# Filling the relative-bias tiles from rows in on-chip memory

## What was changed

The tensor in device memory is gone, and so is the store to it. SyncE waits until ScalarE has copied the rows. Where it had put one transfer with two heads behind an item of the stream, it now puts two with one head each: every one reads its 64 windows from one partition of `frow` and writes 64 partitions of a `stage` tile. There are twelve of them. The bytes that they bring to the tiles are those of before. ScalarE (before `k1sq`) and VectorE (before `V1`) now wait until all twelve have landed, since their tiles take the room of `frow`; a separate wait ahead of the masking is dropped.

```diff
@@ -363,7 +363,6 @@
         return a.rearrange("p (s c) i -> p s c i", s=2)
 
     ps = nc.alloc_psum_tensor("ps", [P, 8, 512], F32)
-    f_dram = nc.dram_tensor("toeplitz_rows", (NG * AH, TSUM), F32)
     late_row = arow[:].rearrange("p a w -> p (a w)")
     late_turned = ps[:, 6, :].rearrange("p (c g r) -> p g c r", c=4, g=4)[:, :, :, 0]
     turned_pair = ps[:, 6, :].rearrange("p (c s i) -> p s c i", c=4, s=2)
@@ -378,7 +377,6 @@
         if_landed = sem("if_landed")
         landed = [sem(f"place{k}_landed") for k in range(len(wraw))]
         end_landed = sem("end_landed")
-        frow_stored = sem("frow_stored")
         stage_landed = sem("stage_landed")
         out_stored = sem("out_stored")
         w_hi = sem("w_hi")
@@ -603,12 +601,13 @@
                     sp.dma_start(wraw[q][:, half:], stream[n, :, half:]).then_inc(end_landed, 16)
                 if STAGES <= n < STAGES + 6:
                     if n == STAGES:
-                        sp.wait_ge(frow_stored, 16)
+                        sp.wait_ge(frow_copied, 1)
                     g, h = divmod(n - STAGES, 2)
-                    src = bass.AP(tensor=f_dram.ap().tensor, offset=(g * AH + h) * TSUM + TO[g],
-                                  ap=[[T_STEP[g], OWN], [2 * TSUM, 2], [1, T_KEYS[g]]])
                     stage = (stage0, stage1, stage2)[g]
-                    sp.dma_start(stage[h * OWN:(h + 1) * OWN], src).then_inc(stage_landed, 16)
+                    for a in range(2):
+                        src = bass.AP(tensor=frow[:].tensor, offset=(g * AH + 2 * a + h) * TSUM + TO[g],
+                                      ap=[[TSUM, 1], [T_STEP[g], OWN], [1, T_KEYS[g]]])
+                        sp.dma_start(stage[h * OWN:(h + 1) * OWN, a, :], src).then_inc(stage_landed, 16)
             sp.wait_ge(out_ready, 1)
             sp.dma_start(out, obuf[:]).then_inc(out_stored, 16)
             sp.wait_ge(out_stored, 16)
@@ -673,8 +672,6 @@
                 w = min(512, TSUM - c0)
                 last = A.copy(frow[:, c0:c0 + w], ps[0:NG * AH, b, 0:w])
             last.then_inc(frow_copied, 1)
-            act.wait_ge(frow_copied, 1)
-            act.dma_start(f_dram.ap(), frow[:]).then_inc(frow_stored, 16)
             act.wait_ge(if_landed, 16)
             act.wait_ge(if_zeroed, 1)
             A.copy(ifhi[:, :, 0:MLH], if_raw[:, :, 0:MLH])
@@ -750,7 +747,7 @@
             A.activation(em4, em4, ACT.Exp).then_inc(em_exp, 1)
 
             block_done(act, "k1")
-            act.wait_ge(frow_stored, 16)
+            act.wait_ge(stage_landed, 16 * 12)
             for h in range(AH):
                 last = A.activation(k1sq[:, h, :], ps[:, BANKS["k1"], h * DH:(h + 1) * DH], ACT.Square,
                                     accum_out=ss1[:, h:h + 1])
@@ -1047,7 +1044,7 @@
             dve.wait_ge(k1_rstd, 1)
             V.tensor_tensor(k1s[:], ps[:, BANKS["k1"], :].rearrange("p (h d) -> p h d", d=DH),
                             ss1.unsqueeze(2).to_broadcast([P, AH, DH]), ALU.mult).then_inc(k1_scaled, 1)
-            dve.wait_ge(frow_stored, 16)
+            dve.wait_ge(stage_landed, 16 * 12)
             block_done(dve, "v1")
             V.tensor_copy(V1[:], ps[:, BANKS["v1"], :]).then_inc(v1_copied, 1)
             V.tensor_scalar(bd[:], own_M.unsqueeze(1).to_broadcast([MLH, MLH, OWN]), -1.0, None,
@@ -1076,7 +1073,6 @@
                                    in1=qs[:].rearrange("p h i -> p (h i)"), op0=ALU.mult,
                                    op1=ALU.mult).then_inc(head_normed, 1)
 
-            dve.wait_ge(stage_landed, 16 * 6)
             V.tensor_tensor(stage0[:, :, 0:8], stage0[:, :, 0:8], neg8.unsqueeze(1).to_broadcast([P, 2, 8]), ALU.add)
             V.tensor_tensor(stage1[:, :, 0:1], stage1[:, :, 0:1], neg8[:, 3:4].unsqueeze(1).to_broadcast([P, 2, 1]),
                             ALU.add).then_inc(stage_ready, 1)
```

## The computation

```python
i = jnp.arange(ATT_BLOCK)[:, None]
j = jnp.arange(2 * ATT_BLOCK)[None, :]
delta = ATT_BLOCK + i - j
valid = (delta >= 0) & (delta <= n_look) & (key_idx >= 0)
bucket = _t5_bucket(jnp.maximum(delta, 0) * dilation)
bias = bias_table[bucket].astype(jnp.float32).transpose(2, 0, 1)
s = jnp.einsum('brhnqd,brhnkd->brhnqk', qb, kb) * (dh ** -0.5) + bias[None, None, :, None]
s = jnp.where(valid[None, None, None], s, -jnp.inf)
```

```python
u = _rms_norm(x, norm1_g[l]) * (1 + scale1) + shift1
proj = u @ w_in[l]
# attention on 3 x 4 heads, mLSTM on 8 heads, both from proj
y = (g_att * y_att + g_ml * y_ml) @ w_out[l]
x = x + gate1 * y
u2 = _rms_norm(x, norm2_g[l]) * (1 + scale2) + shift2
hdn = jnp.square(jax.nn.relu(u2 @ w_ff1[l]))
x = x + gate2 * (hdn @ w_ff2[l])
```

## Baseline

| | before |
|---|---|
| time, median of 3 | 353.44 us |
| profiled execution, its own time | 352.38 us |
| its span, slowest core (core 5) | 350.7 us |
| spans of the eight cores | 347.5 to 350.7 us |
| PE busy | 322.5 us (92%) |
| DVE busy | 155.6 us (44%) |
| ACT busy | 89.3 us (25%) |
| DMA queue of SyncE (q1) | 16848 packets, 112.38 MB, 95.8% of 16 engines |
| HBM read, written | 112.36 MB, 0.33 MB |

### One profiled run, no edit

The page is one execution under the profiler, slowest core; times in us unless marked ns, Lnnn a source line. Parts: engine busy times, 40 slices in busy tenths (PEclk is TensorE's granted clock), DMA queues, the critical chain, the costliest instruction groups (busy, mean ns, idle before and its releaser), DMA issues.

```text
span 350.7 us, 4405 instructions; the slowest of 8 cores (347.5 to 350.7 us)
## 1 busy us (share of the span) xinstructions
PE 322.5 (92%) x1797; PEld 183.3 (52%) x1797; DVE 155.6 (44%) x278; ACT 89.3 (25%) x172; POOL 12.1 (3%) x13
## 2 busy tenths in 40 slices
PE   4869999999999999989999999999793999999975
PEld 0437878776568733654477879862231333333311
DVE  4346565885988644488345526242206011010102
ACT  2543332415257631543212412020301000000000
POOL 0100000200000120022000000000000000000000
PEclk9989999999999999999999999999988788888888
DMA  7999999999999999999999999999999999999980
GB/s 202 292 337 348 340 346 335 271 327 334 333 333 344 335 352 336 346 335 347 343 336 298 344 315 334 337 342 351 345 348 340 339 351 315 332 335 340 353 263 34
DMA packets 17080, 112.97 MB, mean 322 GB/s; under 512 B 2167, under 2 KB 2679, under 8 KB 3876
## 3 DMA queue, kind: packets, MB, share of 16 engines
q1 hardware_dynamic: 16848, 112.38, 95.8%
q10 hardware_dynamic: 212, 0.32, 0.3%
HBM read 112.36 MB, written 0.33 MB: 321 GB/s over the span
## 4 chain that ended last, share of the span: by engine, by line
PE 77%; DMA 15%; DVE 3%; ACT 2%; issue 2%; SPq 1%; DVEq 0%; ACTq 0%
PE ps L1372 25%; DMA wraw<-in_stream 15%; PE ps L1322 11%; PE ps L1323 9%; PE ps L1324 9%; PE ps L1402 3%; PE ps L1308 2%; PE ps L1284 2%; PE ps L1413 2%; PE ps L1538 2%; PE ps L1601 1%; PE ps L1557 1%; PE ps L1496 1%; PE ps L1383 1%; PE ps L1559 1%
## 5 line engine op out<-in xcount | busy, mean ns | idle before, releaser
L954 DVE COPY ybuf<-ps 128x512 f32<-128x512 f32 x13 | 9.0, 690 | 70.4 <-PE ps L1372 69.1
L1322 PE MATMUL ps<-uhi,wparts 128*128 128x512 f32 (+1 forms) x96 | 36.3, 378 | 3.0 <-DVE ulo L925 3.0
L1372 PE MATMUL ps<-wraw,hdn 128*64 128x512 f32 x128 | 35.7, 704 | 2.5 <-DMA wraw<-in_stream 2.5
L1372 PE MATMUL ps<-wraw,ust 128*64 128x512 f32 x160 | 37.0, 596 | 0.0
L1372 PE MATMUL ps<-wraw,u 128*64 128x512 f32 x128 | 35.4, 717 | 1.7 <-issue 1.7
L1323 PE MATMUL ps<-ulo,wparts 128*128 128x512 f32 (+1 forms) x96 | 34.2, 357 | 0.0
L1324 PE MATMUL ps<-uhi,wparts 128*128 128x512 f32 (+1 forms) x96 | 34.2, 356 | 0.0
L876 DVE TENSOR_TENSOR wparts<-wraw,wparts 128x512 fp32r<-128x512 f32 x40 | 28.1, 731 | 6.5 <-ACT wparts L659 6.3
L659 ACT CAST wparts<-wraw 128x512 fp32r<-128x512 f32 x40 | 23.2, 618 | 25.2 <-DMA wraw<-in_stream 17.0
L1322 PEld LDWEIGHTS ps<-uhi,wparts 128*128 128x128 f32 x96 | 18.1, 189 | 14.4 <-issue 10.9
L1372 PEld LDWEIGHTS ps<-wraw,u 128*64 128x64 f32 x128 | 10.8, 161 | 24.1 <-issue 24.1
(11 more groups left out here) (281 smaller groups left out, 483.0 us busy)
## 6 DMA issues: line engine op xcount, KB each, us to landing
wraw<-in_stream SPq DMA_DIRECT2D x103, 1024.0 KB, 22.7
xT<-in_xT SPq DMA_DIRECT2D x4, 512.0 KB, 8.3
wraw<-in_stream SPq DMA_DIRECT2D x2, 512.0 KB, 28.8
stage<-toeplitz_rows SPq DMA_DIRECT2D x2, 256.0 KB, 24.4
out_own<-xown SPq DMA_DIRECT2D x1, 256.0 KB, 2.0
cst<-in_cst SPq DMA_DIRECT2D x1, 230.0 KB, 4.2
oh<-in_oh ACTq DMA_DIRECT2D x1, 181.6 KB
stage<-toeplitz_rows SPq DMA_DIRECT2D x2, 64.0 KB, 21.4
```

Source lines behind the costliest of these rows:

```text
L954: V.tensor_copy(ybuf[:, e % 2, :], ps[:, BANKS[b], :]).then_inc(y_copied, 1)
L1322: T.matmul(o, ah, bh, start=start, stop=False)
L1372: last = T.matmul(ps[side * OWN:(side + 1) * OWN, BANKS[b], :], st[:, row if k0 is None else k0 + k, :], wraw[q][:, c0:c0 + PN], start=row ...
```

## Measured

Run time went up by 1.3%.

The kernel takes 358.12 us after the change (median of 6 runs, 357.30 to 358.53), against 353.77 us before (median of 6, 352.75 to 355.07). The ratio is 1.0127, with a 95% interval of 1.0108 to 1.0146: 4.4 us slower. The forecast was 370 us, in a range of 350 to 382.

The account below looks back on a forecast made before the run. The stream of weights was taken to bound the kernel. An excess of 32 us for the tiles, about 15 us of it filled by stream items, left about 17 us: 353.4 + 17 = 370 us, range 350 to 382.

Parts of the forecast that it names:

- The stream of weights bounds the kernel: Whole kernel: DMA time lost or saved while the tiles are filled should move the end by about as much.
- Waiting for the landed tiles costs nothing: Before the blocks that overwrite the rows: tiles had landed near 87 us, those blocks end near 120 us, so no cost.
- One partition gives all engines together 21 GB/s: Tile transfers, all 16 engines reading one partition at a time: estimated together at one engine's stream pace, 335 / 16.
- All 0.72 MB pay that pace, an excess of 32 us: Tile transfers: at 21 GB/s the 0.72 MB take 34 us, not 2.2.
- The stream's items between the transfers fill 15 us of it: Between the pairs of transfers: five items of 1.05 MB at 3.1 us fill about 15 us, leaving about 17 us.
- The rest of the kernel keeps the lag: After the tiles are filled: the loss moves the end by about as much; later waits shift with the stream, adding nothing.
- The other side: Full pace from one partition: at most 2.4 us saved, up to 2 more from 60-80 us, about 350 us; faster 0.25.

## Review

### Why the prediction was wrong

The direction held, and so did the idea that reads of few partitions stall the engines and so the stream. Which transfers stall did not, and the size was four times too large: 17 us were forecast and 4.4 us came. The main cause of the outcome is that the four transfers for the first bias tile read 0.52 MB in short order from four neighbouring partitions, which feed all 16 DMA engines together at only about 31 GB/s (0.524 MB while their packets started over 17.1 us, 60.0 to 77.1), and at 26 GB/s after the first 2 us. Meanwhile the engines, busy by the profile, moved 180 GB/s in place of 302 from 60 to 80 us. With the same transfers, merely set apart in the queue, the kernel took 352.56 us, a ratio of 0.9967 to the kernel before; with the sources of the four eight partitions apart, 0.9951; with all four reading one partition, 1.0128, the price of the change itself, 1.0127.

Point by point:

- **The stream of weights bounds the kernel, so DMA time lost near 60 us shows at the end.** Right for a loss, though not one to one. The stream was 7.2 us further behind after the stall and 4.4 us late at its last full packets. The last landing moved by 4.2 us, from 341.1 to 345.3.
- **Waiting for the landed tiles costs nothing, and twelve transfers are no dearer than six.** The first was said and the second assumed, and both held. After the change the last tile landed near 90 us (issued at 76.8, landed some 13 us later), and ScalarE's write that waits for it came at 118.7. With all twelve transfers and the new waits, but the rows read from device memory, the kernel took 354.09 us, ratio 1.0003.
- **One partition gives all engines together 21 GB/s, what one engine moves in the stream.** This estimate missed: the pace was 31 GB/s. It also isn't the pace of one partition but of a group of neighbours, since reading partitions 0, 2, 1, 3 and reading partition 0 four times cost the same. In the Trainium skill, "SBUF — State Buffer", the section on the DMA port swizzle puts partitions 0 to 3 on one port and 8, 16 and 24 on three others, and gives about 27 GB/s for one port. The runs agree that 0 to 3 go together and that 8, 16 and 24 don't go with 0. On the pace they agree once the first 2 us are over: 26 GB/s from then on, 31 over the whole stretch.
- **All 0.72 MB pay that pace, an excess of 32 us.** This is the step that failed most: both the bytes that pay and what they pay were too large. The windows of 512 and 256 bytes, 0.2 MB, paid nothing: their packets took 24 ns after the change and 27 ns before, and with only the large windows returned to device memory the kernel took 353.06 us, ratio 0.9969. The excess in DMA engine time was 8.5 us (10.9 us against 2.4 for the 2 KB packets), a quarter of the 32.
- **The stream's items between the transfers fill 15 us of it.** The idea that engines run apart was right, but the sum must be made within the stretch. In the 17 us of the stall each core still moved 239 packets of 8 KB where it had moved 531. The 292 missing are 2.4 MB, or 7.1 us at 335 GB/s, and this is the loss of 7.2 us that the stream shows.
- **The rest of the kernel keeps the lag.** I took this for granted, and it gave back 2.2 us (6.6 us behind at 77 us, 4.4 at the end). Just after the stall reads of device memory still ran faster: an 8 KB packet took 372 ns in place of 390 from 77 to 100 us. (During the stall it took 328 in place of 401; that is already in the 7.2 us.) From 160 to 240 us the kernel before left its DMA engines idle for 1.1% of the time, and the one after for 0.1%. That may be another part, 0.8 us; no run tests it by itself.
- **The other side: on-chip rows relieve device memory by at most 2.4 us.** (With the 2 us more that the slack from 60 to 80 us might give, its sum comes to 349.0 us, not 350.) A gain of this size came, hidden under the stall: with the source spread over 64 partitions the kernel took 352.70 us, 0.4% under the one before, and with the large transfers set apart 352.56 us. That it comes from the relief isn't shown: with only the small windows read on chip, 0.2 MB in place of 0.79 off device memory, it took 353.06 us, 0.3% under, about as much.

Corrected, the sum is 7.2 us lost in the stall, less the 0.6 us by which the stream was ahead when the stall began, less 2.2 us that came back: 4.4 us.

### What to carry to other kernels

A DMA that fans one on-chip row out to many partitions draws on one group of neighbouring partitions, so compare the bytes asked of a group in a row with the pace measured here, 26 to 31 GB/s, and not with the full rate of the engines. In these runs the fan-out was free when such transfers were set apart in the queue, or when their partitions lay eight apart, the only distance tried. Setting them apart alone turned 1.3% slower into 0.3% faster. Look for such a stall in the GB/s of short windows, since the busy share of the DMA engines stayed at 88% and more in every 5 us of it, on every core.

### What the hardware showed that I had not expected

- The price is not in proportion to the bytes. Four transfers of 128 KB from one group, in two pairs with one item of the stream between, cost 682 ns for a packet of 2 KB; with two items between any two of them, 112 ns, which is less than from device memory (153 ns). In the stall 65 of the 256 packets start in the first 2 us, about as many as one transfer has (64), and the rest follow at 26 GB/s. So a group seems to give about one transfer's bytes quickly before the engines wait; no run varies the size of a burst, so where that ends isn't shown.
- A transfer from a single partition over 16 engines is not slow in itself: from partitions 0, 8, 16 and 24 in the same places a packet took 132 ns, as from 64 partitions at once (131 ns).
- A lag and a lead are not alike. The lag of 6.6 us at 77 us was still 5.5 us at 114 us and 4.4 at the end, while the lead of 3.0 us that the stream had with the large transfers set apart was down to 1.0 us at 114 us and gone at 211 (it ended 1.6 us ahead all the same). On that kernel's slowest core the DMA engines were idle for 16% of the time from 80 to 100 us, as SyncE waited for a free place.
